# The first unit split ahead of the scaling columns, 16 products of ones at the start, and retention's V centred ahead of its rounding

### Which function is being tuned?

```python
def _retention(h, w_in, gn_g, w_out):
    proj = h @ w_in
    q, k, v, g = jnp.split(proj, [RET_QK, 2 * RET_QK, 2 * RET_QK + RET_VW], axis=-1)
    ...
    # per chunk: o = (decayed scores) @ v, plus the decayed state of the chunks before it
    ...
    mu = jnp.mean(o, axis=-1, keepdims=True)
    var = jnp.mean(jnp.square(o - mu), axis=-1, keepdims=True)
    o = ((o - mu) * lax.rsqrt(var + EPS)).reshape(B, S, RET_VW) * gn_g.astype(jnp.float32)
    y = (jax.nn.silu(g.astype(jnp.float32)) * o).astype(h.dtype)
    return y @ w_out
```

### What does the change do?

At the start, ScalarE and VectorE split the first unit of weights before they wait for the scaling columns, and TensorE runs 16 products of a 128x128 matrix of ones, whose result nobody reads. In each head, ScalarE writes the scaled V to `sq` with a sum over the width, VectorE turns the four sums into negative means, ScalarE writes the rounded high part of V plus that, and VectorE its remainder. In heads 1 to 3 this stands where V was rounded before; in head 0 it stands behind the rounding of the scores. The product of ones for the mean, VectorE's four subtractions and GpSimd's three additions for it go.

```diff
+            pe.wait_ge(consts_made, 1)
+            for _ in range(WARM):                      # WARM = 16
+                pe.matmul(banks[7][:, 0:P], ones[:, :], ones[:, :], start=True, stop=True)
             ret_head(Lin(0), True)
...
-                def mean():
-                    wait(pe, gn_sum, hd * 6 + 3)
-                    pe.matmul(banks[2][:, :], ones[:, :], acc[:, :], start=True, stop=True).then_inc(gn_done, 1)
...
-                    wait(pe, gn_sum, hd * 6 + 6)
+                    wait(pe, gn_sum, hd * 3 + 3)
...
-                proj(hooks={3: mean})
+                proj()
                 proj(hooks={6: variance})
...
             act.activation(ones_r[:, :], ones[:, :], ACT.Copy).then_inc(consts_made, 1)
+            split(0)
             act.wait_ge(cols_landed, 16)
-            split(0)
...
                 for t in range(TT):
-                    act.activation(rv_h[t], banks[4 + t][:, :], ACT.Copy, scale=rcol[:, t:t + 1]).then_inc(v_hi, 1)
+                    act.activation(sq[:, t, :], banks[4 + t][:, :], ACT.Copy, scale=rcol[:, t:t + 1],
+                                   accum_out=v_sum[:, t:t + 1]).then_inc(v_scaled, 1)
+
+                def centred_his():
+                    for t in range(TT):
+                        wait(act, v_mean, hd * 4 + (t + 1))
+                        act.activation(rv_h[t], sq[:, t, :], ACT.Identity, bias=v_neg[:, t:t + 1]).then_inc(v_hi, 1)
+
+                if not first:
+                    centred_his()
                 if not first:
                     for _ in range(2 if last else 4):
                         split()
...
+                if first:
+                    centred_his()
                 at.step()
                 gate(hd, 0)
...
-                    wait(act, gn_centred, hd * 4 + (c + 1))
+                    wait(act, ret_o, hd * 4 + (c + 1))
                     act.activation(sq[:, c, :], oc[c], ACT.Square).then_inc(gn_sq, 1)
...
-            dve.wait_ge(cols_landed, 16)
-            dve.tensor_tensor(gains_2, colv[:, C_FIN:C_FIN + KT], colv[:, C_LN1:C_LN1 + KT], ALU.mult)\
-                .then_inc(gains_made, 1)
             for j in range(KT):
                 if j == 0:
                     split(0)
+                    dve.wait_ge(cols_landed, 16)
+                    dve.tensor_tensor(gains_2, colv[:, C_FIN:C_FIN + KT], colv[:, C_LN1:C_LN1 + KT], ALU.mult)\
+                        .then_inc(gains_made, 1)
...
                 for t in range(TT):
-                    wait(dve, v_hi, hd * 4 + (t + 1))
-                    dve.scalar_tensor_tensor(rv_l[t], banks[4 + t][:, :], rcol[:, t:t + 1], f32(rv_h[t]),
-                                             ALU.mult, ALU.subtract).then_inc(v_lo, 1)
+                    wait(dve, v_scaled, hd * 4 + (t + 1))
+                    dve.tensor_scalar(v_neg[:, t:t + 1], v_sum[:, t:t + 1], -1.0 / RV, None, ALU.mult).then_inc(v_mean, 1)
+
+                def centred_los():
+                    for t in range(TT):
+                        wait(dve, v_hi, hd * 4 + (t + 1))
+                        dve.scalar_tensor_tensor(rv_l[t], sq[:, t, :], v_neg[:, t:t + 1], f32(rv_h[t]),
+                                                 ALU.add, ALU.subtract).then_inc(v_lo, 1)
+
+                if not first:
+                    centred_los()
...
                     split()
-                    if c == 2:
-
-                        wait(dve, gn_done, hd * 3 + 1)
-                        for e in range(4):
-                            dve.scalar_tensor_tensor(oc[e], banks[2][:, :], -1.0 / RV, oc[e],
-                                                     ALU.mult, ALU.add).then_inc(gn_centred, 1)
+                    if c == 0 and first:
+                        centred_los()
...
-                for k, (src, ready) in enumerate(((oc, ret_o), ([sq[:, c, :] for c in range(4)], gn_sq))):
-                    wait(pool, ready, hd * 4 + 2)
-                    pool.tensor_tensor(acc[:, :], src[0], src[1], ALU.add).then_inc(gn_sum, 1)
-                    for c in (2, 3):
-                        wait(pool, ready, hd * 4 + (c + 1))
-                        wait(pool, gn_sum, hd * 6 + (3 * k + c - 1))
-                        pool.tensor_tensor(acc[:, :], acc[:, :], src[c], ALU.add).then_inc(gn_sum, 1)
+                wait(pool, gn_sq, hd * 4 + 2)
+                pool.tensor_tensor(acc[:, :], sq[:, 0, :], sq[:, 1, :], ALU.add).then_inc(gn_sum, 1)
+                for c in (2, 3):
+                    wait(pool, gn_sq, hd * 4 + (c + 1))
+                    wait(pool, gn_sum, hd * 3 + (c - 1))
+                    pool.tensor_tensor(acc[:, :], acc[:, :], sq[:, c, :], ALU.add).then_inc(gn_sum, 1)
```

More of the change, by code:

```diff
@@ L77 @@
 HALF = S // 2
+WARM = 16
 N_UNITS = U_RET + U_MLP + U_ATT + U_MLP + U_HEADS + U_MERGE + U_WO + U_GLU
@@ L297, in build @@
         flog = small[:, 11, :]
+        v_sum, v_neg = small[:, 8, 0:4], small[:, 9, 0:4]
         sums2 = [small[:, 4, 8 + 4 * n:12 + 4 * n] for n in range(2)]
@@ L338, in build @@
         h_normed = sem("h_normed")
-        rope_tables = sem("rope_tables")
+        tables_made = sem("tables_made")
         rope_ready = sem("rope_ready")
@@ L345, in build @@
         v_lo = sem("v_lo")
+        v_scaled = sem("v_scaled")
+        v_mean = sem("v_mean")
         decay_landed = sem("decay_landed")
@@ L354, in build @@
         gn_done = sem("gn_done")
-        gn_centred = sem("gn_centred")
         gn_sq = sem("gn_sq")
@@ L431, in build @@
         merged = sem("merged")
-        pad_made = sem("pad_made")
         conv_0 = sem("conv_0")
@@ L1843, in y_of @@
             def y_of(hd):
-                wait(dve, gn_done, hd * 3 + 3)
+                wait(dve, gn_done, hd * 2 + 2)
                 y_scale(hd, 0)
@@ L1890, in ret_head @@
                     dve.tensor_tensor(cosr, cosr, rbc[:, :], ALU.mult)
-                    dve.tensor_tensor(sinr, sinr, rbc[:, :], ALU.mult).then_inc(rope_tables, 1)
-                    dve.wait_ge(rope_tables, 1)
+                    dve.tensor_tensor(sinr, sinr, rbc[:, :], ALU.mult).then_inc(tables_made, 1)
+                    dve.wait_ge(tables_made, 1)
                     dve.wait_ge(masks_ready, 1)
@@ L1928, in ret_head @@
                     split()
-                    if c == 2:
-                        wait(dve, gn_done, hd * 3 + 1)
-                        for e in range(4):
-                            dve.scalar_tensor_tensor(oc[e], banks[2][:, :], -1.0 / RV, oc[e],
-                                                     ALU.mult, ALU.add).then_inc(gn_centred, 1)
+                    if c == 0 and first:
+                        centred_los()
                     if c == 3:
-                        wait(dve, gn_done, hd * 3 + 2)
+                        wait(dve, gn_done, hd * 2 + 1)
                         dve.tensor_scalar(gn_ms, banks[3][:, 0:4], 1.0 / RV, EPS, ALU.mult, ALU.add)\
@@ L2528, in _ @@
                 m = dve.memset(cz[n][:, 0:2], 0.0)
-            m.then_inc(pad_made, 1)
-            dve.wait_ge(pad_made, 1)
+            m.then_inc(tables_made, 1)
+            dve.wait_ge(tables_made, 2)
             def taps(pair, n):
```

### Where does the old version spend its time?

How to read it: one execution, slowest core, us unless ns; L and a number is a source line. 1 busy time by engine, 2 the same in 40 slices (tenths; PEclk the granted TensorE clock), 3 DMA queues, 4 the chain that set the end, 5 groups by cost and what they waited for, 6 DMA issues and landing times.

```text
span 2104.1 us, 30452 instructions
## 1 busy us (share of the span) xinstructions
PE 2080.5 (99%) x10614; PEld 1770.9 (84%) x10614; DVE 1403.4 (67%) x2320; ACT 978.2 (46%) x1652; POOL 330.1 (16%) x351
## 2 busy tenths in 40 slices
PE   8999999999999999999999999999999999999998
PEld 6888888789989888887899898878888888888887
DVE  6565554677868753887778687667765456666674
ACT  4433333464554344786645543457652244433342
POOL 4223132210001111443100002312310010000001
PEclk9999999999999999999999999999999999999999
DMA  5222213224234232222132232221222222333232
GB/s 195 84 92 76 100 65 100 70 71 155 99 106 146 97 104 85 91 90 76 61 131 90 100 112 99 96 90 53 76 83 100 100 90 96 109 103 113 99 104 67
DMA packets 58549, 203.77 MB, mean 97 GB/s; under 512 B 6937, under 2 KB 9129, under 8 KB 58448
## 3 DMA queue, kind: packets, MB, share of 16 engines
q1 hardware_dynamic: 54304, 189.82, 26.9%
q0 software_dynamic: 3712, 11.95, 1.9%
q10 hardware_dynamic: 432, 0.66, 0.1%
HBM read 200.27 MB, written 6.06 MB: 98 GB/s over the span
## 4 chain that ended last, share of the span: by engine, by line
PE 93%; ACT 3%; DVE 3%; issue 1%; DMA 0%; POOL 0%; ACTq 0%; DVEq 0%
PE bank L590 29%; PE bank L592 29%; PE bank L591 29%; PE bank L884 1%; PE bank L863 1%; ACT arena L1463 1%; PE bank L899 1%; PE bank L897 1%; DVE w_lo L1753 1%; PE bank L864 1%; ACT w_hi L1189 1%; ACT arena_r L1482 0%; ACT arena_r L1471 0%; DVE h L1811 0%; DMA colv<-in_cols 0%
## 5 line engine op out<-in xcount | busy, mean ns | idle before, releaser
L590 PE MATMUL bank<-x_hi,w_hi 128*128 128x512 f32 x1552 | 610.9, 394 | 1.4 <-issue 0.7
L591 PE MATMUL bank<-x_lo,w_hi 128*128 128x512 f32 x1560 | 608.0, 390 | 0.0
L592 PE MATMUL bank<-x_hi,w_lo 128*128 128x512 f32 x1552 | 605.3, 390 | 0.0
L1753 DVE TENSOR_TENSOR w_lo<-raw,w_hi 128x1024 fp32r<-128x1024 f32 x306 | 409.1, 1341 | 240.6 <-ACT w_hi L1189 240.3
L590 PE MATMUL bank<-arena_r,w_hi 128*128 128x256 f32 (+1 forms) x1328 | 440.1, 331 | 1.5 <-DVE h L1811 1.1
L592 PE MATMUL bank<-arena_r,w_lo 128*128 128x256 f32 (+1 forms) x1328 | 438.8, 330 | 0.0
L591 PE MATMUL bank<-arena_r,w_hi 128*128 128x256 f32 (+1 forms) x1312 | 432.6, 330 | 0.0
L1189 ACT ACTIVATE w_hi<-raw 128x1024 fp32r<-128x1024 f32 x306 | 320.0, 1051 | 192.6 <-PE bank L592 188.9
L590 PEld LDWEIGHTS bank<-x_hi,w_hi 128*128 128x128 f32 x1552 | 291.9, 188 | 62.4 <-issue 2.0
L591 PEld LDWEIGHTS bank<-x_lo,w_hi 128*128 128x128 f32 x1560 | 293.5, 188 | 60.2 <-issue 1.0
L592 PEld LDWEIGHTS bank<-x_hi,w_lo 128*128 128x128 f32 x1552 | 291.6, 188 | 61.5
(11 more groups left out here) (269 smaller groups left out, 2525.2 us busy)
## 6 DMA issues: line engine op xcount, KB each, us to landing
raw<-in_stream SPq DMA_DIRECT2D x354, 512.0 KB, 3.2
arena<-in_rel_pad POOLq DMA_DIRECT2D x16, 256.0 KB, 3.7
bias_strips<-bias_strip_once POOLq DMA_DIRECT2D x12, 320.0 KB, 4.3
out_t<-h SPq DMA_DIRECT2D x8, 256.0 KB, 2.2
h<-in_x_t SPq DMA_DIRECT2D x6, 256.0 KB, 8.4
arena<-in_c_decay POOLq DMA_DIRECT2D x4, 256.0 KB, 3.0
arena<-bias_strips POOLq DMA_DIRECT2D x4, 256.0 KB, 3.7
arena<-bias_strips POOLq DMA_DIRECT2D x8, 128.0 KB, 2.4
```

The source lines that it names most:

```text
L590: pe.matmul(dst, lh, rh, start=start, stop=False, **kw)
L591: pe.matmul(dst, lh, rl, start=False, stop=False, **kw)
L592: return pe.matmul(dst, ll, rh, start=False, stop=stop, **kw)
L1753: dve.tensor_tensor(w_lo[:, s, :], raw[:, s, :], f32(w_hi[:, s, :]), ALU.subtract).then_inc(lo_ready, 1)
```

### What were the times without the change?

| what | before |
|---|---|
| median of 3 runs | 2106.79 us (2106.16 to 2106.81) |
| the profiled execution's own time | 2105.78 us |
| its span in the trace | 2104.1 us |
| TensorE busy | 2080.5 us, 99% of the span |
| VectorE busy | 1403.4 us, 67% |
| ScalarE busy | 978.2 us, 46% |
| GpSimd busy | 330.1 us, 16% |
| TensorE's share of the chain that ended last | 93% |

### What happened to the run time?

The kernel needs nearly the same time, 0.27% more.

The changed kernel takes 2111.74 us (median of 11 runs, 2110.09 to 2112.44) against 2106.07 us for the kernel before in the same comparison. The ratio is 1.0027, with a 95% interval from 1.0019 to 1.0035: it is slower by 5.7 us, 0.27%. The profiled executions show the same: a span of 2110.0 us after, 2104.1 us before, a difference of 5.9 us.

The account below looks back on a forecast made before the run. The prediction took TensorE, busy for 99% of the span, to bound the kernel. It summed -3.5 (mean's product) - 1.7 (start) + 9.3 (waits) + 0.5 (head 0) = +4.6 us, so 2111.4 us, from 2105.5 to 2115.0.

Parts of the forecast that it names:

- No slack at the bank: Heads 1 to 3: VectorE's addition to `h` ends at 143.56 us, right before the next bank's first product at 143.71 us.
- the 3.1 us of the sum: Accumulator reads and added ScalarE passes ahead of the addition to `h`: TensorE waits about 3.1 us in each of three heads.
- the read of the accumulator: Heads 1 to 3, ahead of the addition to `h`: four reads of the accumulator at 0.2 us each.
- the 2.4 us of the estimate: Heads 1 to 3: four more ScalarE passes at about 0.6 us each, with the following split behind them.
- Head 0: In head 0 the centring hides behind a projection but for perhaps 0.5 us.
- The start: First split no longer waits 2.32 us for the columns, products of ones fill idle time; 1.7 us of gain remain.
- some 3 us at first: At the start TensorE may run some 3 us ahead, before part of the lead is lost.
- VectorE's queue of remainders: At the start this queue gets no shorter; VectorE's statistics had waited only 0.92 us for TensorE, so 1.7 us remain.
- The mean's product: Its product goes in each head, saving TensorE 0.87 us per head, 3.5 us in four.
- the waits (9.3 us for 8.3): TensorE's waits for the delayed addition to `h` in heads 1 to 3, put at 9.3 us in all.

### Why the prediction of a slower kernel was right, and where its sizes were off

**The main cause.** The kernel became 5.7 us slower (2111.74 against 2106.07 us) because the centring of V was put ahead of work that TensorE waits for in heads 1 to 3. The additional passes delay ScalarE's next split, the split delays VectorE's remainder, and that delays the addition to `h` that frees a PSUM bank for the output projection. TensorE stood idle for 2.78 us in each of the three heads. With the same passes put behind those additions instead, two tiles behind each pair, and nothing else changed, the waits for these additions fell from 8.8 to 1.4 us in all and the kernel took 2101.94 us: 9.8 us less than the change, and 4.1 us less than before.

**No slack at the bank: right.** The prediction read from one pair of rows that the addition to `h` ended just before the product that needed its bank (143.56 and 143.71 us), and concluded that each delay there is TensorE's. That held, with 2.78 us of wait in each head for the 3.1 us of the sum. The term too large was the read of the accumulator, taken as 0.2 us for each of four: in the trace each read overlaps the next pass (137.33 to 137.52 us, with the next pass from 137.42 us). From ScalarE's first read of V to the end of the four steps it was 2.67 us after (136.74 to 139.41 us) and 2.29 us before, 0.38 us more instead of 0.8:

```profile
138.34 1.84 ACT L1290 ACTIVATE arena_r<-bank,small 128x512 fp32r<-128x512 f32 x3 [4.38 <-PE bank L592]
...
140.63 1.08 ACT L1189 ACTIVATE w_hi<-raw 128x1024 fp32r<-128x1024 f32 x1
```

The four centred passes hold up the split by 2.46 us, close to the 2.4 us of the estimate.

**The clock: not foreseen.** Behind two of the three waits TensorE was granted 1.2 GHz instead of 2.4 GHz for 3.4 us, which is about 1.7 us each. With products of ones filling the wait, the time from ScalarE's first read of V to TensorE's restart stayed the same (8.17 against 8.18 us), but the clock stayed up behind all three waits and the kernel took 2109.61 us. So some 2 us of the loss are the clock's by the medians, 3.4 us by the two stretches in the trace, and the prediction had no term for it.

**Head 0: mis-sized.** The prediction allowed 0.5 us, expecting the centring to hide behind a projection. TensorE waited 1.65 us there: VectorE's four centred remainders took 4.18 us (from 63.21 us), while GpSimd worked from 60.91 to 66.18 us. The same four took 2.74 us in each of heads 1 to 3, where GpSimd stood idle; at that length the wait would have been about 0.2 us, an estimate from these rows. That GpSimd's work is what made them slow was not tested.

**The start: right, and a little larger.** The 1.7 us expected were 2.3 us by the end of head 0's V projection (56.58 against 58.86 us), and in the kernel with the start alone, 2102.91 us, 3.1 us. The forecast of some 3 us at first held: after its first 24 products TensorE was 3.24 us ahead (the short product behind them began at 13.59 instead of 16.83 us). Of this, 1.40 us came from the first product's earlier start (7.94 instead of 9.34 us) and the other 1.84 us from steps of 0.23 instead of 0.43 us in part of what followed. Part was then given back, as forecast: TensorE waited 0.7 us for what VectorE makes of its statistics. The reason given, that VectorE's queue of remainders gets no shorter, so that its statistics gain little more than the 0.92 us by which they had waited for TensorE, held only in part: the queue began earlier (the first remainder at 5.83 instead of 7.31 us), and the statistics ran 1.4 us earlier.

**The mean's product: right.** It was put at 0.87 us a head. In head 0 the lead over the kernel before was 0.71 us at the product with V (67.44 against 68.15 us) and 1.59 us at the variance's products (90.19 against 91.78 us), with the mean in between: 0.88 us. In the kernel with the passes put behind the additions, head 1's and head 2's reads of V lie 100.62 us apart, before 101.16 us; with the wait of about 0.34 us in between that is again 0.88 us.

**The sum by the two traces.** The start -2.3, head 0's wait +1.6, four means -3.5, three waits +8.3, two stretches at half clock +3.4 give +7.5 us. The two spans differ by 5.9 us. The rest of 1.6 us is about what one stretch at half clock costs (1.7 us), and the profiled execution before had one at 1352 us that the one after had not:

```profile
1352.00:1355.00 3.00, 3.00 (x9) 2.27 (x9) 1.38 (x4) 0.00 (x0) 0.00 (x0) 0.55 0.85 332
```

The kernel with only the change's start had one there too; the kernel with the passes moved and the one with the wait filled had none. With one trace of each kernel it stays open whether the centring took it away or chance did.

So the predicted 2111.4 us came this close partly by luck. The sum was +4.6 us where the terms measured give +7.5: the waits (9.3 us for 8.3) and the start (1.7 for 2.3) were taken less favourably than they were, the clock (nothing for 3.4) and head 0 (0.5 for 1.6) too favourably. The stretch at 1352 us made up for part of the difference. And the sum was added to 2106.79 us, the median of the first three executions, where eleven gave 2106.07 us; from there it would have given 2110.7 us.

### What carries over to other kernels?

A pass added to an engine that is only half busy is not free: look at what stands behind it in that engine's order, and follow that to the next buffer that the busy engine needs; here 0.15 us of slack stood against 2.8 us of delay. Where the new work's result is needed late, put it behind the work whose result is needed soon: the same passes, two tiles at a time behind each pair of additions, turned the whole change from a loss of 5.7 us into a gain of 4.1 us. When a change is two changes, measure each by itself: the start alone gained 3.1 us, while the centring as it was placed lost 8.8 us.

### What did the runs show of the hardware?

An idle time of 2.78 us was enough for TensorE's granted clock to fall from 2.4 to 1.2 GHz, but not always: in one execution two such waits were followed by 3.4 us at half clock, and a third of the same length was not. With products of ones in that time, which left 0.53 us of idle time, the clock stayed at 2.4 GHz behind all three. The fall came late, too: behind the second wait, TensorE ran at steps of 0.23 us from 249.59 us and slowed down only at 251.0 us:

```profile
249.59 0.47 PE L592 MATMUL bank<-arena_r,w_hi 128*128 128x512 f32 x1 [2.78 <-DVE h L1823]
...
250.82 0.45 PE L594 MATMUL bank<-arena_r,w_lo 128*128 128x512 f32 x1
251.07 0.63 PE L592 MATMUL bank<-arena_r,w_hi 128*128 128x512 f32 x1
251.50 0.63 PE L593 MATMUL bank<-arena_r,w_hi 128*128 128x512 f32 x1
```

A stretch at half clock also came without idle time: the kernel before slowed down at 1351.31 us, soon behind 2.6 us of products with a single output column (1348.17 to 1350.77 us), and so did the kernel with the start alone, at 1349.17 us. In the traces of the three kernels with the centring the same products were followed by steps of 0.23 us, so what decides it stays open.

```profile
1351.31 0.63 PE L592 MATMUL bank<-x_hi,w_lo 128*128 128x512 f32 x1
```

At the start the steps were 0.43 us from 9.90 us on in the kernel before, and 0.23 us from 8.24 us on in the kernel with 16 products of ones ahead. The column of the granted clock reads 1.00 in both there, so only the steps, the same 0.43 us as in the stretches at 1.2 GHz and 0.23 us as in those at 2.4 GHz, speak for the two levels. The Trainium skill says on its page "TensorE: Matmul & The Clock Gate" (Part 1, "What's actually happening") that "the default state is throttled, and activity releases the throttle". These steps agree, 0.43 us without activity ahead and 0.23 us with it.
